# Earlier halves of two expert weight loads, and an unevenly spread last load, in a one-core attention and mixture-of-experts block

## The chip, the core and the metric

The kernel runs on one core of a Trainium2 chip. The core has TensorE (PE in the profile), VectorE (DVE), ScalarE (ACT), GpSimd (POOL) and SyncE (SP), and 16 DMA engines that carry all its transfers. SP does nothing here but wait and issue transfers. The metric is the device time of one execution in microseconds (us). The time before the change is the median of 3 runs.

## The reference, cut to what matters

```python
# D_MODEL = 1024, SEQ = 256, CTX = 256, 16 heads, 32 experts, top 4, float32
h  = modulate(rms_norm(x, g0), sh1, sc1)
y  = neighbourhood_attention(q, k, v, k_ctx, v_ctx, rpb) @ w_o
x  = x + g1 * rms_norm(y, norm_g[1])
h2 = modulate(rms_norm(x, norm_g[2]), sh2, sc2)

logits = h2 @ w_router + b_router              # 256 x 32
top_val, top_idx = lax.top_k(logits, 4)
gates = jax.nn.softmax(top_val)
for each expert e, for its rows xb of h2:      # w_gu[e]: 1024 x 2048, w_down[e]: 1024 x 1024
    gu   = xb @ w_gu[e] + b_gu[e]
    gate = minimum(gu[:, :1024], 7); up = clip(gu[:, 1024:], -7, 7)
    y_e  = ((up + 1) * gate * sigmoid(1.702 * gate)) @ w_down[e] + b_down[e]
moe[token] += gates[token, e] * y_e[row]
x = x + g2 * rms_norm(moe, norm_g[3])
```

All 32 experts' weights are read, 12 MB for each, whatever the routing is.

## The kernel before

**Stages.** Up to about 213 us the kernel computes the modulation vectors, the projections and the attention. Then come the output projection, the first residual (x1), the second norm, the router and the top 4 of each token. From 251 us on it runs the experts, one after the other, in blocks of 32 token slots. An expert has one or more blocks (47 in all). At the end the sum over the experts is normed and added to x1, which was kept in DRAM (`x1_kept`) meanwhile.

**Units and places.** An expert's weights are six units of 2048 KB, 16 KB on each of the 128 partitions: units 0 to 3 are `w_gu` (256 of its rows each), units 4 and 5 are `w_down` (512 rows each). They go through 11 places in turn: six in `warena`, four in `parena`, one in `work` (L311, `unit_at`). Unit u of expert e is written as soon as the unit that held the place has been used. Units of the same number share a semaphore, `unit_in[u]`, and SP waits for unit u of expert e-1 to land before it issues unit u of expert e (L431). So up to six units are under way.

**Expert 1.** Its first five units go to places that hold other things until the experts begin. Unit 2 is first in `parena`, words 0 to 4D (D is 1024). Unit 3 has `parena` from 12D to 16D: `qT`, the queries, in 12D to 14D, and x (later x1) in 14D to 16D. Unit 4 has `work` from 3D to 7D: the scaled residual in 3D to 5D, the squares in 5D to 6D, and small early tensors in 6D to 7D. When the queries are dead, their space is used for scratch: the turned shift vector `sh2T`, the router's weights `wr_sb`, `logits`, `eq`, `geq`, `member` and `begun`.

Some of these loads are made in halves of 1024 KB, 8 KB to a partition (`load_half`, listed in `HALVED`), since the halves of a place come free at different times. SP issues in this order: unit 3 of expert 0 and half 0 of unit 2 (L391, L393), units 0 and 1 in halves as the output projection goes through its weights (L401), x1 to DRAM (L404), half 1 of unit 2 (L406), unit 4 (L411), unit 3 (L419), then unit 5 and all later experts by `load_expert`. Unit 4 waits for `pos_ps` (TensorE has counted the members of each expert, L812), and unit 3 for `gates_ready` (L1430, the last use of the scratch).

**A block on TensorE** (`expert`, L874): bias matmuls, four groups of 16 matmuls on the gate-and-up units (L889), the sum of the block before (`combine`, L837), the next block's gather (L823), turns through the identity (L913, L918), then 32 `w_down` matmuls (L933): f = 0 to 3 on unit 4, f = 4 to 7 on unit 5, with a turn (L830) between. Such a matmul has two passes in the profile where both operands are float32, so 16 written matmuls of L933 are 32 rows there. For the last expert, 10 matmuls of the identity follow each gate-and-up unit but the last (L899); their result is not used.

**The end.** After unit 5 of expert 31, SP issues the load of `x1_kept` (L441). After the last L933 come ScalarE's copy of the result (L1159), a last `combine`, and then VectorE and ScalarE norm, scale and add (L1169 to L1504), and four stores (L445). VectorE begins that only when x1 is back.

## Time and profile before

| | before |
|---|---|
| time, median of 3 runs | 1197.0 us (1196.18 to 1199.81) |
| time of the profiled execution | 1198.39 us |
| its span, first to last instruction | 1196.6 us |
| mean granted clock of TensorE | 0.940 |
| TensorE matmul busy | 990.1 us, 83% of the span |
| DVE / ACT / POOL busy | 274.9 / 251.7 / 67.5 us |
| moved by the DMA engines | 456.68 MB, mean 382 GB/s |
| issued by SP | 437.19 MB in 42392 packets |

The profile is of one execution. Its page gives busy times, the span in 40 slices of 29.9 us with the rate of the DMA engines in each, and the chain of work that ended last. The trace behind it answers for any stretch: what each engine did, what it waited for, and, for a transfer, the time from issue to landing.

### The profile page before, as it was taken

The page shows a single profiled execution, that of the slowest core. Times are in us where ns is not written, and L with a number is a line of the kernel's source. Part 1 is how long each engine was busy: PE and PEld are TensorE (multiplying, and loading weights), DVE is VectorE, ACT ScalarE, POOL GpSimd, SP SyncE. Part 2 cuts the span into 40 slices and gives each one's busy share as a digit, 9 for nine tenths or more (in the row PEclk, how much of TensorE's full clock was granted, in tenths as well). Part 3 has the DMA queues.
Part 4 walks back from the last instruction along what each step waited for, and adds up shares of the span by engine and source line. Part 5 has one row for each costly group of instructions (what it writes and reads, how often), then busy time and mean ns, then how long its engine had stood idle before and what let it go on. Part 6 is the DMA issues. An engine that isn't in the chain of part 4 may idle for free.

```text
span 1196.6 us, 23159 instructions
## 1 busy us (share of the span) xinstructions
PE 990.1 (83%) x9438; PEld 459.0 (38%) x9438; DVE 274.9 (23%) x703; ACT 251.7 (21%) x495; POOL 67.5 (6%) x96
## 2 busy tenths in 40 slices
PE   7999999989966799999867856778998679866676
PEld 5887654544322244444322312232443224321233
DVE  1488564251100011111100100111121011100002
ACT  2531264232211122222211211121222112211112
POOL 0122046310000000000000000000000000000000
PEclk9999999999988899999988988998999889988878
DMA  8996883799999955999999999999999999999995
GB/s 355 398 359 216 202 308 147 260 387 426 428 429 427 427 241 205 428 427 426 428 427 428 428 427 428 427 426 428 426 428 427 427 429 406 427 428 428 427 427 243
DMA packets 47628, 456.68 MB, mean 382 GB/s; under 512 B 6053, under 2 KB 8101, under 8 KB 22377
## 3 DMA queue, kind: packets, MB, share of 16 engines
q1 hardware_dynamic: 42392, 437.19, 88.1%
q0 software_dynamic: 5168, 18.48, 4.5%
q8 instruction: 55, 0.90, 0.3%
q14 instruction: 13, 0.10, 0.0%
HBM read 453.56 MB, written 2.10 MB: 381 GB/s over the span
## 4 chain that ended last, share of the span: by engine, by line
DMA 52%; PE 40%; DVE 5%; issue 1%; ACT 1%; SPq 1%; DVEq 0%; POOL 0%; ACTq 0%
DMA parena<-in_w_down 25%; DMA warena<-in_w_down 24%; PE psum L889 14%; PE psum L933 8%; PE psum L694 3%; PE psum L837 2%; PE psum L823 2%; PE psum L580 2%; DMA h<-in_w_ada 2%; PE psum L666 1%; PE psum L711 1%; DMA warena<-in_w_ada_first 1%; PE psum L782 1%; DMA work<-in_w_ada 1%; DVE work L1259 1%
## 5 line engine op out<-in xcount | busy, mean ns | idle before, releaser
L889 PE MATMUL psum<-warena,work 128*32 128x512 f32 x1712 | 238.0, 691 | 81.3 <-DMA warena<-in_w_gu 81.3
L889 PE MATMUL psum<-parena,work 128*32 128x512 f32 x1040 | 141.9, 674 | 46.1 <-DMA parena<-in_w_gu 46.1
L1470 DVE TENSOR_SCALAR work<-psum 128x256 f32<-128x256 f32 x47 | 20.0, 425 | 645.9 <-PE psum L889 645.9
L889 PEld LDWEIGHTS psum<-warena,work 128*32 128x32 f32 x1712 | 57.5, 116 | 237.0 <-issue 133.4
L1149 ACT ACTIVATE work<-work 128x256 f32<-128x256 f32 x47 | 19.6, 416 | 502.3 <-DVE work L1470 502.3
L933 PE MATMUL psum<-warena,work 128*32 128x256 f32 x1664 | 104.0, 387 | 19.8 <-DMA warena<-in_w_down 12.2
L933 PE MATMUL psum<-parena,work 128*32 128x256 f32 x1152 | 72.6, 388 | 19.0 <-DMA parena<-in_w_down 13.6
L889 PEld LDWEIGHTS psum<-parena,work 128*32 128x32 f32 x1040 | 34.7, 114 | 138.2 <-issue 92.2
L933 PEld LDWEIGHTS psum<-warena,work 128*32 128x32 f32 x1664 | 49.3, 110 | 59.0 <-DMA warena<-in_w_down 13.7
L1149 ACT ACT_TABLE_LOAD x47 | 60.3, 1283 | 1.3 <-issue 0.5
L837 PE MATMUL psum<-work 32*128 32x256 f32 x768 | 56.0, 406 | 0.6 <-ACT work L1159 0.6
L837 PEld LDWEIGHTS psum<-work 32*128 32x128 f32 x768 | 35.5, 189 | 51.1 <-issue 49.8
L933 PEld LDWEIGHTS psum<-parena,work 128*32 128x32 f32 x1152 | 34.4, 111 | 46.8 <-DMA parena<-in_w_down 15.4
L823 PE MATMUL psum<-h,work 128*32 128x256 f32 x768 | 51.4, 385 | 0.7 <-DVE work L1401 0.7
L1401 DVE TENSOR_SCALAR work<-slot_no,pos 128x32 f32 (+1 forms) x96 | 18.6, 239 | 137.1 <-issue 137.0
L889 PE MATMUL psum<-work 128*32 128x512 f32 x256 | 35.3, 671 | 11.2 <-DMA work<-in_w_gu 11.2
L1159 ACT COPY work<-psum 128x256 f32<-128x256 f32 x47 | 17.5, 372 | 107.0 <-PE psum L933 107.0
L1156 ACT COPY work<-psum 128x256 f32<-128x256 f32 x47 | 17.5, 372 | 92.7 <-PE psum L830 92.7
L1151 ACT COPY work<-psum 128x256 f32<-128x256 f32 x47 | 17.5, 372 | 76.6 <-PE psum L913 76.6
L580 PE MATMUL psum<-parena,warena 128*128 128x256 f32 x128 | 29.5, 382 | 1.0 <-DVE parena L1201 1.0
L823 PEld LDWEIGHTS psum<-h,work 128*32 128x32 f32 x768 | 20.0, 109 | 24.7 <-issue 15.3
L1464 DVE TENSOR_SCALAR work<-slot_no,pos,gates 128x128 f32 x94 | 28.4, 344 | 0.6
(220 smaller groups left out, 1067.3 us busy)
## 6 DMA issues: line engine op xcount, KB each, us to landing
warena<-in_w_gu SPq DMA_DIRECT2D x66, 2048.0 KB, 29.3
parena<-in_w_gu SPq DMA_DIRECT2D x46, 2048.0 KB, 29.3
warena<-in_w_down SPq DMA_DIRECT2D x36, 2048.0 KB, 29.3
parena<-in_w_down SPq DMA_DIRECT2D x23, 2048.0 KB, 29.3
work<-in_w_gu SPq DMA_DIRECT2D x12, 2048.0 KB, 29.3
work<-in_w_down SPq DMA_DIRECT2D x5, 2048.0 KB, 24.9
warena<-in_w_ada_first SPq DMA_DIRECT2D x16, 512.0 KB, 15.0
warena<-in_w_qkv SPq DMA_DIRECT2D x4, 2048.0 KB, 27.5
```

The lines of the kernel that those rows point to most:

```text
L580: mm = pe.matmul(q_at(n), wq_sb[:, k, n * P:(n + 1) * P], hT[:, k, 0:SEQ], start=False, stop=(k == KC - 1), skip_group_check=True)
L694: mm = pe.matmul(psum[:, kv_bank(blk, j), :], lhsT, rhs, start=(k == 0 and i == 0), stop=(k == KC - 1 and i == 2))
L823: mm = pe.matmul(xg_at[part_rows(q), :], sel[:, t, :], h2[:, t, q * PW:(q + 1) * PW], start=(t == 0), stop=(t == TT - 1))
L837: mm = pe.matmul(moe_acc(t)[:, q, :], selT[part_rows(q), t * P:(t + 1) * P], y_sb[part_rows(q), :], start=False, stop=last, skip_group_che ...
L889: mm = pe.matmul(gate_up[part_rows(q)], xgT[:, k % PC, k // PC, :], gate_and_up(unit[k // 2][:, k % 2 * GU:(k % 2 + 1) * GU], q), start=Fa ...
L933: mm = pe.matmul(y_at[part_rows(q), :], hidT[:, f % 2, f // 4 * 2 + f % 4 // 2, :], unit[down][:, c0:c0 + PW], start=(f == 0), stop=(f == ...
L1149: act.activation(sig_sb, gate_sb, ACT.Sigmoid, scale=ALPHA).then_inc(sig_ready, 1)
L1151: act.copy(hidT, turned(hidT_at)).then_inc(hidT_sb, 1)
L1156: act.copy(xgT, turned(xgT_at)).then_inc(xgT_sb, 1)
L1401: ins = dve.tensor_scalar(sel[:, t, :], slot_no[:, bass.ds(j0 + 1, SLOTS)], pos[:, t, bass.ds(e, 1)], None, ALU.is_equal)
L1464: ins = dve.tensor_scalar(sel_gate[:, t], slot_no[:, bass.ds(j0 + 1, SLOTS)].unsqueeze(1) .to_broadcast([P, PARTS, SLOTS]), pos[:, t, bass ...
L1470: dve.tensor_scalar(gate_sb, psum[:, GATE_UP, 0:PW], LIMIT, None, ALU.min).then_inc(swiglu, 1)
```

## The change

It has four parts.

- **Scratch.** `sh2T`, `wr_sb`, `logits`, `eq`, `geq`, `member` and `begun` leave the place of the queries. They now lie in `work` (`logits` in `gates`), above places of early tensors that are dead by then.
- **Halves.** Units 3 and 4 of expert 1 are loaded in halves. Half 0 of unit 3 (the queries' place) is issued when expert 0's unit 3 has landed, ahead of the halves of units 0 and 1. Half 1 follows when x1 is in DRAM. Half 0 of unit 4 waits for `h2_ready`, half 1 for the gates.
- **Last unit.** Unit 5 of expert 31 is loaded in two halves by columns, each in seven transfers: one of rows 0 to 79 and six of eight rows each. Each half has a semaphore of its own, and TensorE waits for half 0 ahead of f = 4 and for half 1 ahead of f = 6.
- **Identity matmuls.** After f = 3 of the last expert, TensorE makes four more matmuls of the identity (8 passes). Their result is not used.

```diff
-        sh2T = parena[:, 12 * D:13 * D]...
-        begun = parena[0:1, 12 * D:12 * D + 256]...
-        eq, geq = (parena[:, 13 * D + i * 256:13 * D + (i + 1) * 256]...
-        wr_sb = parena[:, 13 * D + 256:13 * D + 512]...
+        sh2T = work[:, 4 * D:5 * D].rearrange("p (k n) -> p k n", k=KC)
+        late_at = 7 * D - 800
+        wr_sb = work[:, late_at:late_at + 256]...
+        logits = gates
...
-        HALVED = ((0, 1), (1, 0), (1, 1), (1, 2))
+        SPREAD = 80
+        LAST_LOADS = 1 + (P - SPREAD) // 8
+        HALVED = ((0, 1), (1, 0), (1, 1), (1, 2), (1, 3), (1, 4))
...
             sp.wait_ge(unit_in[2], landed(0, 2))
             load_half(sp, 1, UNITS, 2, 0)
+            sp.wait_ge(unit_in[3], landed(0, 3))
+            load_half(sp, 1, UNITS, 3, 0)
             for u in range(2):
...
             load_half(sp, 1, UNITS, 2, 1)
 
-            sp.wait_ge(h2_ready, TT)
-            sp.wait_ge(pos_ps, 1)
-            sp.wait_ge(unit_in[4], landed(0, 4))
-            load_unit(sp, 1, UNITS, 4)
-
             sp.wait_ge(x1a_ready, 2 * TT)
             sp.wait_ge(squares, TA + 4 * TT)
             sp.wait_ge(x1_out, 16)
+            load_half(sp, 1, UNITS, 3, 1)
+
+            sp.wait_ge(h2_ready, TT)
+            sp.wait_ge(unit_in[4], landed(0, 4))
+            load_half(sp, 1, UNITS, 4, 0)
+            sp.wait_ge(pos_ps, 1)
             sp.wait_ge(blocks_ready, 1)
             sp.wait_ge(gates_ready, 1)
-            sp.wait_ge(unit_in[3], landed(0, 3))
-            load_unit(sp, 1, UNITS, 3)
+            load_half(sp, 1, UNITS, 4, 1)
...
-                    load_unit(sp, e, start, u)
+                    if (e, u) == (E - 1, UNITS - 1):
+                        rows = w_down[e, BANK:2 * BANK, :].rearrange("(p c) n -> p c n", c=4)
+                        for b in range(2):
+                            place = unit_at(start, u)[:, b * GU:(b + 1) * GU]
+                            src = rows[:, 2 * b:2 * b + 2, :].rearrange("p c n -> p (c n)")
+                            sp.dma_start(place[0:SPREAD], src[0:SPREAD]).then_inc(last_in[b], 16)
+                            for p in range(SPREAD, P, 8):
+                                sp.dma_start(place[p:p + 8], src[p:p + 8]).then_inc(last_in[b], 16)
...
-                        if f % 4 == 0:
+                        if last and f >= 4:
+                            if f % 2 == 0:
+                                pe.wait_ge(last_in[f // 2 - 2], 16 * LAST_LOADS)
+                        elif f % 4 == 0:
                             pe.wait_ge(unit_in[down], landed(e, down))
...
                         elif f == 3:
                             mm.then_inc(units_used, 1)
+                            if last:
+                                for i in range(4):
+                                    pe.matmul(psum[:, GATE_UP, 0:P], ident[:], ident[:], start=True, stop=True)
```

SP's transfers from half 0 of expert 1's unit 2 on, before (a row `128x2048` is a half, `128x4096` a whole unit; the second row holds the halves of units 0 and 1):

```order
L328 DMA parena<-in_w_gu 128x2048
L328 DMA warena<-in_w_gu 128x2048 x4
L404 DMA x1_kept<-parena 128x2x1024
L328 DMA parena<-in_w_gu 128x2048
L322 DMA work<-in_w_down 128x4096
L322 DMA parena<-in_w_gu 128x4096
```

and after the change:

```order
L335 DMA parena<-in_w_gu 128x2048 x2
L335 DMA warena<-in_w_gu 128x2048 x4
L413 DMA x1_kept<-parena 128x2x1024
L335 DMA parena<-in_w_gu 128x2048 x2
L335 DMA work<-in_w_down 128x2048 x2
```

The first row now has a second half, that of unit 3, ahead of the four in `warena`; its other half stands ahead of unit 4, and the whole unit 3 at the end is gone.

SP's last rows, before (the first load is unit 4 of expert 31, the second unit 5):

```order
L322 DMA parena<-in_w_down 128x4096
L342 ISA
L322 DMA warena<-in_w_down 128x4096
L439 TENSOR_LOAD first_block
L439 ISA x2
L342 ISA
L441 DMA warena<-x1_kept 128x2x1024
```

and after:

```order
L325 DMA parena<-in_w_down 128x4096
L349 ISA
L446 DMA warena<-in_w_down 80x2048
L448 DMA warena<-in_w_down 8x2048 x6
L446 DMA warena<-in_w_down 80x2048
L448 DMA warena<-in_w_down 8x2048 x6
L457 TENSOR_LOAD first_block
L457 ISA x2
L349 ISA
L459 DMA warena<-x1_kept 128x2x1024
```

One transfer has become 14, and x1 comes back behind them in the queue.

TensorE in the last block's `w_down` part, before (two turns of the hidden rows, f = 0 to 3, a turn, f = 4 to 7):

```order
L913 MATMUL psum<-ident,work 128x128 x2
L918 MATMUL psum<-ident,work 128x128 x2
L933 MATMUL psum<-parena,work 32x256 x16
L926 REGISTER_ALU
L830 MATMUL psum<-ident,work 128x128 x2
L933 MATMUL psum<-warena,work 32x256 x16
```

and after:

```order
L931 MATMUL psum<-ident,work 128x128 x2
L936 MATMUL psum<-ident,work 128x128 x2
L954 MATMUL psum<-parena,work 32x256 x16
L962 MATMUL psum<-ident 128x128 x4
L944 REGISTER_ALU
L848 MATMUL psum<-ident,work 128x128 x2
L954 MATMUL psum<-warena,work 32x256 x16
```

The four identity matmuls stand between f = 3 and the turn.

## Rows read from the trace of the kernel before

**Rows 1.** The page: the rate in 40 slices of the span
```profile
GB/s 355 398 359 216 202 308 147 260 387 426 428 429 427 427 241 205 428 427 426 428 427 428 428 427 428 427 426 428 426 428 427 427 429 406 427 428 428 427 427 243
```

**Rows 2.** Stretches: length, busy us and instructions per engine, clock, DMA share, GB/s
```profile
221.00:226.00 5.00, 5.00 (x18) 2.61 (x18) 3.61 (x9) 1.71 (x6) 0.38 (x1) 1.00 0.04 16
226.00:237.00 11.00, 11.00 (x39) 5.69 (x38) 1.42 (x3) 1.86 (x5) 3.09 (x2) 1.00 0.85 280
...
324.00:416.00 92.00, 59.46 (x552) 19.64 (x548) 9.23 (x31) 10.28 (x19) 0.00 (x0) 0.85 1.01 427
...
437.00:463.00 26.00, 25.51 (x316) 11.12 (x312) 5.49 (x18) 6.61 (x12) 0.00 (x0) 1.00 0.00 1
463.00:1180.00 717.00, 575.83 (x6125) 225.09 (x6116) 97.86 (x320) 116.92 (x213) 0.00 (x0) 0.93 1.00 425
```

**Rows 3.** SP's issues in order of time: start, us, what
```profile
225.28 11.45 SPq L328 DMA_DIRECT2D warena<-in_w_gu  x4
239.37 0.38 SPq L404 DMA_DIRECT2D x_kept<-parena  x1
243.33 0.33 SPq L328 DMA_DIRECT2D parena<-in_w_gu  x1
245.99 0.33 SPq L322 DMA_DIRECT2D work<-in_w_down  x1
250.40 0.33 SPq L322 DMA_DIRECT2D parena<-in_w_gu  x1
253.05 0.33 SPq L322 DMA_DIRECT2D warena<-in_w_down  x1
```

**Rows 4.** Time to landing of loads issued at 210.7, 225.3 to 236.4, 250.4, 253.0
```profile
DMA to landing us min/median/max: 10.8/10.8/10.8
...
DMA to landing us min/median/max: 5.0/5.1/5.2
...
DMA to landing us min/median/max: 10.5/10.5/10.5
...
DMA to landing us min/median/max: 12.8/12.8/12.8
```

**Rows 5.** The tile x1_kept: its store (least) and its load back (most)
```profile
L441 SPq DMA_DIRECT2D warena<-x_kept x1: 383/383/383, 1154.2 to 1154.2; - x1
...
DMA to landing us min/median/max: 4.8/17.7/30.7
```

**Rows 6.** Timeline, TensorE at the expert with many blocks: start, us, what [idle before <-releaser]
```profile
404.42 3.52 PE L889 MATMUL psum<-warena,work 128*32 128x512 f32 x16 [2.86 <-DMA warena<-in_w_gu]
...
414.21 2.28 PE L933 MATMUL psum<-parena,work 128*32 128x256 f32 x32 [0.91 <-DMA parena<-in_w_down]
```

**Rows 7.** Timeline of the last block
```profile
1170.44 2.50 PE L899 MATMUL psum<-ident 128*128 128x128 f32 x20
...
1177.85 1.93 PE L933 MATMUL psum<-parena,work 128*32 128x256 f32 x32 [0.24 <-ACT work L1151]
...
1179.71 0.50 PE L830 MATMUL psum<-ident,work 128*128 128x128 f32 x2
...
1182.53 3.59 PE L933 MATMUL psum<-warena,work 128*32 128x256 f32 x32 [2.31 <-DMA warena<-in_w_down]
...
1187.90 1.48 DVE L1484 TENSOR_TENSOR h<-psum,g_row 128x512 f32<-128x512 f32 x2 [11.01 <-PE psum L837]
```

**Rows 8.** Stretches around the last unit's landing, columns as in rows 2
```profile
1178.00:1180.00 2.00, 2.00 (x34) 1.07 (x27) 0.00 (x0) 0.28 (x1) 0.00 (x0) 1.00 0.92 381
1180.00:1182.00 2.00, 0.22 (x2) 0.03 (x1) 0.00 (x0) 0.37 (x1) 0.00 (x0) 1.00 0.46 193
1182.00:1184.00 2.00, 1.48 (x16) 0.79 (x20) 0.00 (x0) 0.00 (x0) 0.00 (x0) 0.63 0.36 147
1184.00:1186.00 2.00, 2.00 (x24) 0.59 (x13) 0.00 (x0) 0.00 (x0) 0.00 (x0) 0.52 0.02 8
```

**Rows 9.** SP's first issues, one behind the other
```profile
2.67 2.13 SPq L354 DMA_DIRECT2D warena<-in_w_ada_first  x4
```

More of the change, by code:

```diff
@@ L107, in build @@
         x1T = parena[:, 2 * D:4 * D].rearrange("p (k n) -> p k n", k=KC)
-        sh2T = parena[:, 12 * D:13 * D].rearrange("p (k n) -> p k n", k=KC)
-        begun = parena[0:1, 12 * D:12 * D + 256].rearrange("p (e n) -> p e n", e=E)
-        eq, geq = (parena[:, 13 * D + i * 256:13 * D + (i + 1) * 256]
-                   .rearrange("p (t k e) -> p t k e", t=TT, k=TOPK) for i in range(2))
         hT_hi_r, hT_lo_r = (a[:].rearrange("p (k n) -> p k n", k=KC) for a in (hT_hi_r, hT_lo_r))
@@ L180, in build @@
         pick = sb("pick", [3 * E, SLOTS], BF16)
-        wr_sb = parena[:, 13 * D + 256:13 * D + 512].rearrange("p (k e) -> p k e", k=KC)
         early_at = [6 * D]
@@ L210, in build @@
         context_min, negmax, psumexp, rsum = (early(PAIRS * TT, 2) for _ in range(4))
-        logits = parena[:, 13 * D + 768:13 * D + 768 + TT * E].rearrange("p (t e) -> p t e", t=TT)
         top8 = sb("top8", [P, TT, 8])
@@ L219, in build @@
         g4 = sb("g4", [P, TT, TOPK])
-        member = (parena[:, 13 * D + 896:13 * D + 896 + TT * E // 2].bitcast(BF16)
+        gates = sb("gates", [P, TT, E])
+        sh2T = work[:, 4 * D:5 * D].rearrange("p (k n) -> p k n", k=KC)
+        late_at = 7 * D - 800
+        wr_sb = work[:, late_at:late_at + 256].rearrange("p (k e) -> p k e", k=KC)
+        geq, eq = (work[:, late_at + i * 256:late_at + (i + 1) * 256]
+                   .rearrange("p (t k e) -> p t k e", t=TT, k=TOPK) for i in range(2))
+        begun = work[0:1, late_at + 512:late_at + 768].rearrange("p (e n) -> p e n", e=E)
+        member = (work[:, late_at + 768:late_at + 800].bitcast(BF16)
                   .rearrange("p (t e) -> p t e", t=TT))
-        gates = sb("gates", [P, TT, E])
+        logits = gates
         pos = sb("pos", [P, TT, E])
@@ L235, in build @@
         x1_out, x1_back = sem("x1_out"), sem("x1_back")
+        last_in = [sem(f"last_in{b}") for b in range(2)]
         const_ready = sem("const_ready")
@@ L324, in load_half @@
         def load_half(sp, e, start, u, c):
-            src = (w_gu[bass.ds(e, 1), 2 * u * P:2 * (u + 1) * P, :]
-                   .rearrange("o (p c) n -> (o p) c n", c=2))
-            sp.dma_start(unit_at(start, u)[:, c * GU:(c + 1) * GU], src[:, c, :]).then_inc(unit_in[u], 16)
+            if u < GU_UNITS:
+                src = w_gu[e, 2 * u * P:2 * (u + 1) * P, :].rearrange("(p c) n -> p c n", c=2)[:, c, :]
+            else:
+                at = (u - GU_UNITS) * BANK
+                src = (w_down[e, at:at + BANK, :]
+                       .rearrange("(p c) n -> p c n", c=4)[:, 2 * c:2 * c + 2, :].rearrange("p c n -> p (c n)"))
+            sp.dma_start(unit_at(start, u)[:, c * GU:(c + 1) * GU], src).then_inc(unit_in[u], 16)
         def landed(e, u):
@@ L431, in load_expert @@
                     sp.wait_ge(unit_in[u], landed(e - 1, u))
-                    load_unit(sp, e, start, u)
+                    if (e, u) == (E - 1, UNITS - 1):
[6 more added lines that the diff above has]
+                                sp.dma_start(place[p:p + 8], src[p:p + 8]).then_inc(last_in[b], 16)
+                    else:
+                        load_unit(sp, e, start, u)
             sp.wait_ge(blocks_ready, 1)
```

## The prediction

> **What bounds the kernel now.** I read the rate of the DMA engines in the 40 slices first [rows 1]. From the tenth slice on it stands at 426 to 429 GB/s nearly everywhere, which is as fast as this core's weights ever come, with a dip at 241 and 205 and a smaller one at 406. Then the stretches [rows 2]. From 324 to 416 us the weights bound the kernel: DMA share 1.01, TensorE 59.46 of 92 us. From 437 to 463 us nothing is moved: an expert with several blocks holds the places, and TensorE bounds alone. From 463 to 1180 us the share is 1.00 again at 425 GB/s.
>
> A start of that stream that comes earlier must therefore get through the pause at 437 us to be worth anything. It does if the expert with many blocks starts on the word of a load. The timeline shows it: its first block waits 2.86 us for a gate-and-up unit at 404.42 and 0.91 us for unit 5 at 414.21 [rows 6], and from there TensorE works without a gap until it frees the places. So the pause moves with the loads ahead of it, and all that follows moves with the pause. One unit of 2048 KB (2.10 MB) at 427 GB/s is 4.91 us, a half 2.46 us.
>
> Ahead of the stream lies a hole: from 221 to 226 us the share is 0.04 [rows 2], since the next halves wait for the output projection until 225.28 [rows 3].
>
> At the end, unit 5 lands when TensorE has waited 2.31 us. The last 32 passes of L933 then take 3.59 us, where the 32 before took 1.93 us [rows 7]. The granted clock tells why: 1.00 up to 1182, then 0.63 and 0.52 [rows 8], so it fell to the lower of its two levels, 1.2 GHz, after an idle wait. And the DMA engines don't end together: after 1180 us their share is 0.46 and 0.36, then 0.02 [rows 8].
>
> **Scratch and halves.** VectorE, ScalarE and TensorE make the same scratch operations on other addresses, so I cost them at nothing. What changes is one issue. Half 0 of expert 1's unit 3 waits only for expert 0's unit 3, which lands at 210.7 + 10.8 = 221.5 [rows 4]. An isolated half takes 5.0 to 5.2 us to landing [rows 4], so it lands at about 226.6, of which the moving is 2.46 us, in the hole. SP would otherwise stand idle until 225.28, so it blocks nobody; the first half behind it starts at 225.28 as before.
>
> After x1 is formed, before: half 1 of unit 2 at 243.33, unit 4 (two halves' worth) at 245.99, unit 3 (two) at 250.40, unit 5 at 253.05 [rows 3]. After: half 1 of unit 2 at 243.33, half 1 of unit 3 when x1 is stored, 239.37 + 4.8 = 244.2 [rows 3, 5], half 0 of unit 4 right behind it, half 1 of unit 4 with the gates at 250.40. So three halves are queued by 246 as before, but one half instead of two at 250.40. Would the queue run dry? The load of 250.40 landed at 260.9, which becomes 258.4; the next one, issued at 253.05, took 12.8 us [rows 3, 4]. Of an isolated half's 5.1 us, 5.1 - 2.46 = 2.6 us is not moving, so that load can move from 255.7 at the latest, while the queue has work until about 258.4 - 2 = 256. It doesn't run dry, and everything behind is early by one half. **Gain 2.46 us**, if all of it passes (bounds: nothing, and 2.9 if the earlier start at 244.2 also fills some of the slack before 250).
>
> In 324 to 416 us TensorE has 32.5 us to spare [rows 2], so it isn't the next bound there, and in 463 to 1180 us it has 141 us.
>
> **The end.** Everything from 404 us on is earlier by the same 2.46 us, so I take this part in the old profile's time. Three things change.
>
> First, the identity matmuls. 20 passes take 2.50 us [rows 7], so 8 passes cost 1.00 us, and they lie on TensorE's path: the turn of 1179.71 comes at 1180.71, and f = 4 is ready at 1181.2. Nothing hides this. They keep TensorE busy where it used to wait.
>
> Second, the landing. One DMA engine moves 427 / 16 = 26.7 GB/s, so a row of 8 KB takes 0.307 us. After 1180 us, 193 x 2 + 147 x 2 + 8 x 2 = 696 KB are moved [rows 8]. With a share near one half, this is the work of eight engines: 87 KB each, 3.3 us, while the other eight ended shortly before 1180 (share 0.92 in 1178 to 1180). So half the engines run some 3.5 us behind. Before, each engine moves 16 half-rows of unit 5 (8 KB each). If a transfer of eight rows takes one row on each of eight engines, these get 2 x (5 + 6) = 22, and the others 2 x 5 = 10. That is 12 x 0.307 = 3.7 us of difference. If the eight are the leading ones, both groups end together: the late group at 1182.5 - 6 x 0.307 = 1180.7, the leading one at 1182.5 - 3.5 + 6 x 0.307 = 1180.8. The first half is there at 1182.5 - 11 x 0.307 = 1179.1.
>
> How a transfer is split is on a page: by the Trainium skill, "DMA: Bandwidth & Descriptors", section "Why a DMA increments its semaphore by 16 and not by 1", a transfer of eight rows issued from SP runs on the eight lowest-numbered engines, and one of 80 rows on all 16. No row of the trace shows an engine's number; by that rule alone the sum is as I made it, if the lowest eight lead.
>
> Third, what TensorE does. Half 0 is there (1179.1) before f = 4 is ready (1181.2), half 1 (1180.8) before f = 6 (1182.2). TensorE no longer waits, so the clock has no idle stretch after which to fall, and the 32 passes take 1.93 us instead of 3.59. They end at 1181.2 + 1.93 = 1183.1 instead of 1182.53 + 3.59 = 1186.1. **Gain 3.0 us.** The bounds: 1.3 us if the clock falls all the same (1181.2 + 3.59 = 1184.8), and 3.5 if the eight passes cost half of what I took.
>
> Even if the transfers of eight rows spread evenly over all engines, half 1 lands at 1182.5, the last 16 passes end at 1183.5, and 2.6 us are gained. The uneven spread is thus worth 0.4 us here, where the halves and the identity matmuls are worth the rest.
>
> SP issues 14 transfers instead of one. Unit 5 goes out just ahead of the load of x1, which is issued at 1154.2 [rows 5], so at about 1153. Four in a row took 2.13 us [rows 9], 0.53 each, so some 7.5 us: all are out by about 1161, while unit 5 begins to move after 1172 (4.91 us before it ends). Behind them is the load of x1, which took 30.7 us to landing [rows 5] and landed at about 1185. With the groups even it ends earlier, at 1180.8 + 2.46, so about 1183.5 with its landing. VectorE needs it at 1187.90 - 3.0 = 1184.9 [rows 7]. That is close, but not late.
>
> **Sum.** 2.46 + 3.0 = 5.4 us. The profiled execution has a span of 1196.6 us and a time of 1198.39, 1.8 us outside it; its span becomes 1191.2. The median of the runs, 1197.0, becomes **1191.6 us**. A measurement of this kernel can tell about 0.3%, 3.6 us, from no change.
>
> **Rivals.** (A) *The eight rows go to engines that lag.* Every number above stands but for the landing: half 0 at 1182.5 - 5 x 0.307 = 1181.0, half 1 at 1182.5 + 6 x 0.307 = 1184.4. TensorE ends f = 5 at 1182.2 and waits 2.2 us, about as long as before (2.31), so the clock falls and 16 passes take half of 3.59: the end is at 1186.2, as before. Only the early half is left: 1194.5. For it: nothing in the trace says which eight get the rows. Against it: 22 rows would then have been given to the wrong group, or to a mixed one, and I have no row for that either. I hold it at one in seven.
>
> A rule speaks for this rival: the Trainium skill, "DMA: Bandwidth & Descriptors", section "Latency and other measured facts", says that DMA engines 7 and 15 are usually slower than the others. Engine 7 would be among the lowest eight, and half 1 waits for the last engine of all; by it the time is that of this rival, and 0.04 of this rival's chance is for it. The rows show a lag of about half the engines, not of two, so I don't take it as the likeliest.
>
> (B) *The early half doesn't get through.* It starts at 221.5, when some engines still finish older loads, and if it pushes the four halves, the store of x1 (share 0.85 from 226 to 237) and so the issue that waits for this store, or if the queue does run dry at 255, the gain of the first part is 0 to 1.2 us. Against it are the 2.6 us worked out above and 1.2 us of slack in 226 to 237. With nothing gained there: 1197.0 - 3.0 = 1194.0.
>
> (C) *Slower: the eight-row transfers crowd on fewer engines.* With m engines each of these has 10 + 96/m rows of 8 KB: 22 for eight, 34 for four, 58 for two, 106 for one, where 16 were moved before. On leading engines half 1 lands at 1182.5 - 3.5 + (n - 16) x 0.307: 1184.5 for four, 1191.9 for two, 1206.6 for one. With 1.8 us for the last passes and 2.46 gained early, the kernel is about even at four, 5 us slower at two (1202), and 20 us slower at one (1217). So it decides below four. Nothing in the trace excludes it, since every large load here has 128 rows.
>
> (D) *Neither part works*, A and B at once: 1196 to 1197, no change.
>
> **How the numbers follow.** The forecast (5.4 us, or with its bounds 4 to 6.5) 0.62; A 0.14; B 0.10; C 0.04; D 0.04; a larger gain than 6.5 us, with the early start at 244.2 filling slack as well, 0.06. The range goes from 1197.0 - 7 = 1190.0 (a little lower for the spread of the runs, 1189.7) up past A and B to 1195.0. Faster by over 0.3% means below 1193.4: the forecast, the larger gain, and a few of A and B where they lose only part, 0.74. Within 0.3%: the rest of A and B, and D, 0.22. Slower: C, 0.04.
>
> **What would show it.** In the new profile a load of `in_w_gu` is issued at about 221.5 and the share in 221 to 226 rises to about a half. The unit behind (issued at 253.05) lands at about 263.4 instead of 265.9. The waits at 404.42 and 414.21 come 2.5 us earlier, and so does the restart after the pause. At the end the last 32 passes of L933 (there L954) take 1.9 us with no wait ahead and a clock of 1.00, and the share of the DMA engines falls from 0.9 to 0 within a microsecond or two. A wait of 2 us ahead of f = 6 with a share of one half behind it would mean A, the restart at its old time B, and a landing after 1184 C.

## The result

The changed kernel takes 1202.28 us (median of 19 runs, 1198.88 to 1207.5) where the kernel before takes 1197.99 us (19 runs beside it, 1194.68 to 1201.67). The ratio is 1.0043, 95% interval 1.0032 to 1.0055. It is slower by about 5 us (4.3 between the two medians); the forecast was faster by 5.4 us. The profiled execution of the changed kernel took 1206.19 us, 3.9 above its median, so its end shows the loss somewhat larger than it usually is.

| | before | after |
|---|---|---|
| time of the profiled execution, span | 1198.39, 1196.6 us | 1206.19, 1203.4 us |
| TensorE matmul busy | 990.1 us | 994.0 us |
| mean granted clock | 0.940 | 0.935 |
| moved by the DMA engines, mean rate | 456.68 MB, 382 GB/s | 456.68 MB, 379 GB/s |

First the early part. The stretches of [rows 2] in the profile after, with the same columns:

```profile
221.00:226.00 5.00, 5.00 (x15) 2.43 (x15) 3.61 (x9) 1.68 (x5) 0.64 (x1) 1.00 0.64 220
250.00:324.00 74.00, 70.90 (x816) 29.41 (x820) 18.86 (x55) 16.26 (x29) 0.00 (x0) 0.98 1.01 424
324.00:416.00 92.00, 62.24 (x592) 21.63 (x584) 9.24 (x31) 11.94 (x21) 0.00 (x0) 0.85 1.01 428
```

SP's issues there, which answer to [rows 3], and the restart after the pause:

```profile
225.02 11.45 SPq L335 DMA_DIRECT2D warena<-in_w_gu  x4
239.11 0.38 SPq L413 DMA_DIRECT2D x_kept<-parena  x1
243.07 1.41 SPq L335 DMA_DIRECT2D parena<-in_w_gu  x2
244.58 5.84 SPq L335 DMA_DIRECT2D work<-in_w_down  x2
252.80 0.35 SPq L325 DMA_DIRECT2D warena<-in_w_down  x1
...
461.95 3.93 SPq L325 DMA_DIRECT2D warena<-in_w_gu  x3
```

The hole is filled: the share in 221 to 226 us is 0.64 instead of 0.04, from a half issued at 220.0 that took 5.2 us to landing. The next unit, issued at 252.80, landed 9.6 us later, at 262.4 instead of 265.9. TensorE, at the two waits of [rows 6], and all it does then, is 2.3 to 2.4 us earlier:

```profile
402.13 3.48 PE L907 MATMUL psum<-warena,work 128*32 128x512 f32 x16 [2.75 <-DMA warena<-in_w_gu]
...
411.77 2.27 PE L954 MATMUL psum<-parena,work 128*32 128x256 f32 x32 [0.72 <-DMA parena<-in_w_down]
```

The restart is 2.5 us earlier (461.95 for 464.42), and the issue of expert 31's last unit 3 us earlier (1150.19 for 1153.21). Up to here the kernel is ahead. Then the end, the timeline of the last block, which answers to [rows 7]:

```profile
1180.91 3.44 PE L954 MATMUL psum<-parena,work 128*32 128x256 f32 x32 [6.03 <-DMA parena<-in_w_down]
1184.27 1.16 PE L962 MATMUL psum<-ident 128*128 128x128 f32 x8
1185.27 0.40 PE L848 MATMUL psum<-ident,work 128*128 128x128 f32 x2
...
1186.34 1.07 PE L954 MATMUL psum<-warena,work 128*32 128x256 f32 x16 [0.67 <-DMA warena<-in_w_down]
1190.45 1.61 PE L954 MATMUL psum<-warena,work 128*32 128x256 f32 x16 [3.04 <-DMA warena<-in_w_down]
```

and stretches of the same end, columns as before (DMA share and GB/s last), which answer to [rows 8]:

```profile
1168.00:1170.00 2.00, 1.57 (x15) 1.38 (x13) 0.00 (x0) 0.00 (x0) 0.00 (x0) 1.00 1.09 410
1170.00:1172.00 2.00, 1.88 (x16) 0.42 (x16) 0.00 (x0) 0.00 (x0) 0.00 (x0) 1.00 1.02 229
...
1176.00:1178.00 2.00, 0.00 (x0) 0.00 (x0) 0.00 (x0) 0.00 (x0) 0.00 (x0) 0.80 0.90 186
1182.00:1184.00 2.00, 2.00 (x24) 0.90 (x16) 0.00 (x0) 0.00 (x0) 0.00 (x0) 0.50 0.77 180
1186.00:1188.00 2.00, 1.07 (x16) 0.42 (x16) 0.00 (x0) 0.07 (x1) 0.00 (x0) 1.00 0.57 201
```

The DMA engines stay busy (share 1.02), but from 1170 us on they move 229 and then 180 to 200 GB/s instead of 427. It begins when the first engines come to the divided unit, and it hits what is queued ahead of it too: unit 4, a whole unit of 128 rows, took 35.5 us to landing, while the unit before it took 29.7:

```profile
DMA to landing us min/median/max: 35.5/35.5/35.5
```

The trace's packet records, one for each row of a unit or a half, say where the time went. A row of 8 KB of the divided unit took 0.62 us on average. The first one starts at 1169.13, and the eight leading engines had their share of unit 4 landed by then or soon after (1169.7 to 1170.7). The other eight still had rows of 16 KB of unit 4 to move, and from 1170.7 on these took 1.36 us each instead of 0.61; their shares landed from 1176.7 to 1180.8. TensorE waits 6.03 us for unit 4, where the prediction had no wait, then 0.67 for half 0 and 3.04 for half 1. The last of the `w_down` passes end at 1192.1 instead of 1186.1. While TensorE waited for unit 4 the clock fell: it was 0.50 from 1178 to 1184 us, and the 32 passes on that unit took 3.44 us.

### The profile page after: what moved, and what is told of

Same layout as the page of the kernel before. It is cut to its first block, busy times and chain, and to the rows that moved or that the text cites. A ratio compares the mean times of both kernels' runs of the same rounds, so it can differ in the third digit from the quotient of the medians.

```text
span 1203.4 us, 23189 instructions
## 1 busy us (share of the span) xinstructions
PE 994.0 (83%) x9446; PEld 462.4 (38%) x9446; DVE 275.0 (23%) x703; ACT 252.1 (21%) x495; POOL 67.7 (6%) x96
## 2 busy tenths in 40 slices
DMA packets 48155, 456.68 MB, mean 379 GB/s; under 512 B 6196, under 2 KB 8244, under 8 KB 22520
## 3 DMA queue, kind: packets, MB, share of 16 engines
q1 hardware_dynamic: 42920, 437.19, 88.4%
## 4 chain that ended last, share of the span: by engine, by line
DMA 54%; PE 37%; DVE 5%; issue 1%; ACT 1%; SPq 1%; DVEq 0%; POOL 0%; ACTq 0%
DMA warena<-in_w_down 26%; DMA parena<-in_w_down 24%; PE psum L907 13%; PE psum L954 8%; PE psum L712 3%; PE psum L855 2%; PE psum L598 2%; PE psum L841 2%; DMA h<-in_w_ada 2%; PE psum L684 1%; PE psum L729 1%; DMA warena<-in_w_ada_first 1%; PE psum L800 1%; DMA work<-in_w_ada 1%; DVE work L1283 1%
## 5 line engine op out<-in xcount | busy, mean ns | idle before, releaser
L954 PE MATMUL psum<-warena,work 128*32 128x256 f32 x1664 | 104.4, 387 | 18.8 <-DMA warena<-in_w_down 11.5
L855 PE MATMUL psum<-work 32*128 32x256 f32 x768 | 58.9, 424 | 0.5 <-ACT work L1183 0.5
```

What stands on the lines that cost most here:

```text
L855: mm = pe.matmul(moe_acc(t)[:, q, :], selT[part_rows(q), t * P:(t + 1) * P], y_sb[part_rows(q), :], start=False, stop=last, skip_group_che ...
L954: mm = pe.matmul(y_at[part_rows(q), :], hidT[:, f % 2, f // 4 * 2 + f % 4 // 2, :], unit[down][:, c0:c0 + PW], start=(f == 0), stop=(f == ...
```

## The experiments

All are edits of the changed kernel unless said. The diffs are cut: `LAST_LOADS`, the number of transfers that TensorE waits for, follows each division and isn't shown, and where another division of the last unit is shown with plus lines alone, they stand in place of the three lines that `even_halves` removes. The lines of the three probes are additions. Times are ratios to the kernel before, with their intervals; a difference in us is worked out from the ratios. What is read from a profile is of one execution. An "entrance of the memory", in the expectations, is one of the ports of the rule under "The rows".

**The two parts apart.** `early_alone` has the scratch and the early halves, and the end as it was before:

```diff
-                    if (e, u) == (E - 1, UNITS - 1):
...
-                    else:
-                        load_unit(sp, e, start, u)
+                    load_unit(sp, e, start, u)
...
-                            if last:
-                                for i in range(4):
-                                    pe.matmul(psum[:, GATE_UP, 0:P], ident[:], ident[:], start=True, stop=True)
```

> The last unit is loaded whole again and the four identity matmuls are gone; what stays of the change is the scratch and the halves of units 3 and 4 of expert 1. If the early part gives what the changed kernel's trace shows in its middle (restart after the pause 2.4 us earlier), this is faster than the kernel before by 2.4 to 3 us, ratio 0.9975 to 0.998, and the last 32 passes take 3.6 us at the lower clock as before. If the early part also pays for what it gains later (a rival: the slow end has to do with where the stream stands), the gain is gone: ratio 1.000 or above.

Measured: 0.9976 (0.9966 to 0.9986), 1194.02 us for 1196.36. The early part gives 2.9 us by the ratio (1.7 to 4.1), as the theory had it. One thing is not as expected, in its timeline:

```profile
1177.54 0.50 PE L839 MATMUL psum<-ident,work 128*128 128x128 f32 x2
1180.49 1.93 PE L942 MATMUL psum<-warena,work 128*32 128x256 f32 x32 [2.45 <-DMA warena<-in_w_down]
```

TensorE waited 2.45 us there, a little longer than the 2.31 of [rows 7], and the 32 passes took 1.93 us, not 3.59, with the granted clock at 1.00. An idle wait of this length doesn't always bring the clock down.

`tail_alone` is the kernel before with the changed end, its diff the lines on `last_in`, `SPREAD` and L962 of the change.

> The kernel before with the changed end alone (80 rows and eight-row transfers, two semaphores, identity matmuls), scratch and halves as before. If the two parts of the change add up, it is slower than before by what the changed kernel lost (5 us) plus what early_alone gained (2.9 us): ratio 1.0065 to 1.008. If the early part and the end disturb each other, it is within 0.3% of before.

Measured: 1.0082 (1.0061 to 1.0102). The end alone costs 9.8 us of 1196.9. Together the parts make 0.9976 x 1.0082 = 1.0058, just above what both together show (1.0032 to 1.0055) and well within what the two intervals allow. Within the noise they add up.

**Which part of the end.** `even_halves` keeps the two semaphores, the rows of 8 KB and the identity matmuls, but each half is one transfer:

```diff
-                            sp.dma_start(place[0:SPREAD], src[0:SPREAD]).then_inc(last_in[b], 16)
-                            for p in range(SPREAD, P, 8):
-                                sp.dma_start(place[p:p + 8], src[p:p + 8]).then_inc(last_in[b], 16)
+                            sp.dma_start(place, src).then_inc(last_in[b], 16)
```

> As the changed kernel, but each half of the last unit is one transfer over all 128 rows. Theory (the row sets of the uneven transfers make the stream slow from the moment they begin): the rate stays at 427 GB/s to the end, unit 4 lands 29.3 us after its issue, the last matmuls take 1.9 us without a long wait, and the time is 5 us below before (ratio 0.9957). Rival (rows of 8 KB, the two semaphores or the longer queue make the end slow): the rate halves as in the changed kernel, unit 4 lands after 35 us, ratio above 1.002.

Measured: 0.9969 (0.9960 to 0.9979), 3.7 us faster than before. The slow end is gone, so the division of the rows is its cause; TensorE waits only for half 1, and for less than a microsecond:

```profile
1180.53 1.07 PE L952 MATMUL psum<-warena,work 128*32 128x256 f32 x16 [0.86 <-DMA warena<-in_w_down]
```

A row of 8 KB of the last unit took 0.31 us on average. But it is only 0.8 us better than `early_alone`, where I had expected 2 or more, and the intervals overlap.

`many_128` queues 16 transfers, each of all 128 rows:

```diff
+                            for c in range(0, GU, 256):
+                                sp.dma_start(place[:, c:c + 256], src[:, c:c + 256]).then_inc(last_in[b], 16)
```

> As even_halves, but each half goes in eight transfers of 128 rows x 1 KB, so 16 transfers are queued where the changed kernel has 14. If the number of queued transfers makes the end slow, unit 4 lands after 33 us or more and the ratio is above 1.001. If not, the end is as in even_halves or a little slower for the short rows, ratio 0.997 to 0.999.

Measured: 0.9962 (0.9949 to 0.9976). The number of transfers is no cause.

`one_48` has no transfer of eight rows at all:

```diff
-                            for p in range(SPREAD, P, 8):
-                                sp.dma_start(place[p:p + 8], src[p:p + 8]).then_inc(last_in[b], 16)
+                            sp.dma_start(place[SPREAD:P], src[SPREAD:P]).then_inc(last_in[b], 16)
```

> As the changed kernel, but rows 80 to 127 of each half are one transfer on all engines (3 rows each) instead of six of eight rows. If the eight-row transfers cause the whole slowdown, the time is that of even_halves, ratio about 0.997. By the times alone of 80 rows (4.8 us where the engines' own rate gives 4.1) and of 48 rows (4.35 for 3.5) it is 1 to 3 us slower than even_halves: ratio 0.998 to 0.9995. If the 80-row transfer is the cause, it is as slow as the changed kernel, 1.004.

Measured: 1.0033 (1.0020 to 1.0045), 7.7 us above `even_halves`. I had expected at most 3: the eight-row transfers are not the main thing, and what is worst is already there with 80 and 48 rows on all engines.

`strided_8` takes every sixth row instead of eight neighbours:

```diff
-                            for p in range(SPREAD, P, 8):
-                                sp.dma_start(place[p:p + 8], src[p:p + 8]).then_inc(last_in[b], 16)
+                            for p in range(6):
+                                sp.dma_start(place[SPREAD + p:P:6], src[SPREAD + p:P:6]).then_inc(last_in[b], 16)
```

> As the changed kernel, but each eight-row transfer takes every sixth row of rows 80 to 127 instead of eight neighbours. Theory (neighbouring rows share entrances of the memory, and engines that wait there hold up all behind them): the rate before the end rises clearly above the 180 to 230 GB/s of the changed kernel, unit 4 lands nearer to 30 us than to 35, ratio 0.998 to 1.001. Rival (transfers on eight engines are dear in themselves): no change, ratio 1.003 to 1.005.

Measured: 1.0046 (1.0034 to 1.0058), as the rival had it. TensorE did wait less for unit 4 (3.16 us, not 6.03), but the 80-row transfers were still there, as `one_48` shows, so this run tells little about the eight-row ones.

**The rows.** `two_64` and `step_64` differ in nothing but which 64 rows go together:

```diff
+                            for p in range(0, P, 64):
+                                sp.dma_start(place[p:p + 64], src[p:p + 64]).then_inc(last_in[b], 16)
```

```diff
+                            for p in range(2):
+                                sp.dma_start(place[p:P:2], src[p:P:2]).then_inc(last_in[b], 16)
```

> As even_halves, but each half of the last unit is two transfers of 64 rows, rows 0 to 63 and rows 64 to 127, each on all engines. Theory (each entrance of the memory takes what one DMA engine delivers, and rows 0 to 63 lie behind one half of the entrances, rows 64 to 127 behind the other): the rate falls to about 215 GB/s in each transfer, unit 4 lands late, the ratio is 0.998 to 1.003, slower than step_64 by over 2 us. Rival (any transfer of fewer than 128 rows is slow): as slow as step_64.

> As two_64, with the same number of transfers, rows and bytes, but one has the even rows and one the odd rows. Theory: each transfer reaches all entrances, the rate stays above 350 GB/s and the ratio is that of even_halves, 0.996 to 0.998. Rival (fewer than 128 rows is slow in itself): as two_64.

Measured: `two_64` 1.0039 (1.0024 to 1.0053), `step_64` 0.9966 (0.9953 to 0.9979). Same bytes, rows, sizes, engines and number of transfers, and 8.7 us between them. The stretches of `two_64`:

```profile
1168.00:1170.00 2.00, 2.00 (x24) 0.73 (x20) 0.34 (x2) 0.00 (x0) 0.00 (x0) 1.00 0.98 221
1170.00:1172.00 2.00, 2.00 (x34) 1.07 (x28) 1.41 (x5) 0.42 (x1) 0.00 (x0) 1.00 1.00 197
```

and of `step_64`:

```profile
1168.00:1170.00 2.00, 1.54 (x17) 1.03 (x19) 0.00 (x0) 0.00 (x0) 0.00 (x0) 1.00 0.96 410
1170.00:1172.00 2.00, 2.00 (x28) 0.77 (x22) 0.50 (x2) 0.04 (x1) 0.00 (x0) 1.00 1.03 434
```

Blocks of 64 neighbours run at half the rate, at the full share of the engines. By the packet records a row of 8 KB took 0.58 us on average in `two_64` and 0.31 in `step_64`. The Trainium skill states a rule that gives this, "SBUF — State Buffer", section "Door 1: The DMA port swizzle": there are 16 ports, the partition divided by 4, modulo 8, picks the pair, and whether the partition is 64 or above picks the one of the two. The trace agrees: rows 0 to 63 reach 8 of 16 ports, and the rate was 221 and 197 GB/s, about half of 427.

One thing stays open in all these runs. A row is chosen at its place in DRAM and at its partition at once, so no run tells a crowd where the rows are read from one where they are written. That it is the receiving side rests on the rule; its figures were on record before `behind_probe` ran, and the table below shows how far they came true.

**The price of a division.** `alone_probe` is `even_halves` with ten sets of loads after the last store, each waited for alone:

```diff
+            sp.dma_start(dst, src).then_inc(alone, 16)
+            sp.wait_ge(alone, 16)
+            sp.dma_start(dst[0:SPREAD], src[0:SPREAD]).then_inc(alone, 16)
+            sp.wait_ge(alone, 32)
...
```

> As even_halves, with ten sets of loads added after the last store, each waited for before the next, rows of 8 KB, only for their times from issue to landing; the time of the kernel grows by some 50 us. An even half of 128 rows took 5.1 us alone, 2.46 of it moving. Theory 1, the DMA engines alone count (0.307 us a row on each): 80 rows 4.1 us, 64 rows 3.8, 48 rows 3.5, 8 rows 2.9, six of 8 rows 4.5 to 5, in either choice of rows. Theory 2, the rows share fewer entrances of the memory when they lie side by side: 80 and 64 rows 5.1 us, 48 rows (80 to 127) up to 5.1, 8 neighbouring rows about 3.8, six of 8 neighbouring rows 6 to 10, six of 8 rows six apart close to theory 1. Theory 3, a transfer on fewer than all engines has a high price of its own: six of 8 rows are slow in either choice of rows, 64 and 80 rows are not.

SP's issues, in order of time: 128, 80, 64, 48 and 8 rows, six of 8 neighbours, six of every sixth row, four of every fourth row of 0 to 31, four of 8 neighbours of these, and eight rows of 2 KB:

```profile
1190.36 0.34 SPq L468 DMA_DIRECT2D warena<-in_w_down  x1
1195.45 0.35 SPq L470 DMA_DIRECT2D warena<-in_w_down  x1
1200.28 0.53 SPq L472 DMA_DIRECT2D warena<-in_w_down  x1
1205.16 0.32 SPq L474 DMA_DIRECT2D warena<-in_w_down  x1
1209.51 0.32 SPq L476 DMA_DIRECT2D warena<-in_w_down  x1
1212.16 1.96 SPq L479 DMA_DIRECT2D warena<-in_w_down  x6
1219.17 4.09 SPq L482 DMA_DIRECT2D warena<-in_w_down  x6
1225.13 2.64 SPq L485 DMA_DIRECT2D warena<-in_w_down  x4
1229.61 1.30 SPq L488 DMA_DIRECT2D warena<-in_w_down  x4
1234.74 0.27 SPq L490 DMA_DIRECT2D warena<-in_w_down  x1
```

The difference of two starts is a set's time. 128 rows took 5.09 us, 80 rows 4.83, 64 rows 4.88, 48 rows 4.35, 8 rows 2.65. So 64 rows cost nearly what 128 do, where the engines' own rate gave 3.8: theory 2, but for 8 rows, which came cheaper than its 3.8. With several eight-row transfers, count from the last issue: four of neighbours took 1234.74 - 1229.61 - 1.30 = 3.8 us, four of every fourth row 1.8 us. Rows that aren't neighbours take SP about 0.6 us an issue instead of 0.3, so part of this is only that they are issued further apart: the whole sets took 5.13 and 4.48 us. The packet records leave that out: a row took 0.64 us on average in the four of neighbours and 0.41 in the four of every fourth row (0.77 and 0.44 in the sets of six). So the first do crowd, and the second hardly.

`lag_probe` is `even_halves` with tiny loads behind the last unit:

```diff
+            sp.dma_start(lag_sb[0:1, 0:16], w_down[0, 0:1, 0:16]).then_inc(lag[0], 16)
+            sp.dma_start(lag_sb[0:2, 16:32], w_down[0, 0:2, 0:16]).then_inc(lag[1], 16)
+            sp.dma_start(lag_sb[0:4, 32:48], w_down[0, 0:4, 0:16]).then_inc(lag[2], 16)
+            sp.dma_start(lag_sb[0:8, 48:64], w_down[0, 0:8, 0:16]).then_inc(lag[3], 16)
+            sp.dma_start(lag_sb[0:16, 64:80], w_down[0, 0:16, 0:16]).then_inc(lag[4], 16)
```

> As even_halves, with five tiny loads (1, 2, 4, 8 and 16 rows of 64 bytes) queued right behind the last unit, into a tile of their own. Each lands when the last of the engines that carry it has done what is queued before. If the engines that carry an eight-row transfer lead, its landing comes 2 to 4 us before that of the 16-row one; if some of them lag, the two land within 1 us of each other, and the steps from 1 to 2 to 4 rows tell how many.

The profile gives a time to landing for the 16-row load alone (28.0 us), so I took the 31 packets of 64 bytes from the trace's packet records. Their starts, in us:

```
1172.28 .29 .31 .39 .40 .40 .41 .41 .42 .43 .44 .46 .57 .58 .70 .85 .86 .87 .89  1173.48 .50
1175.86 .89  1176.01 .39 .85  1177.14 .15 .52 .56 .57
```

21 packets are early and 10 late, by 3 to 5 us. If the eight-row load runs on the lowest eight engines, engine 0 has five packets, engine 1 four, engines 2 and 3 three each, 4 to 7 two each, and 8 to 15 one each. The ten late ones stand as six alone and two pairs, eight engines in all. This fits two late engines among 4 to 7 and six among 8 to 15. The trace's semaphore events say the same without counting packets: of the eight engines of the eight-row load six landed by 1174.2 and two at 1177.9 and 1178.3, of the 16 of the last load eight by 1174.4 and eight from 1176.5 to 1178.5. So the lag is there and as large as I had read it from [rows 8], and the eight that would get more rows are six leading and two lagging ones. That they are the lowest eight rests on the rule cited in the prediction; the counts agree with it. The lag isn't the same in every execution, though. Between the eighth and the ninth engine to land the last whole unit lay 2.4 us in the profile of before and 0.9 in that of `early_alone`.

**The identity matmuls.** `even_halves_noid`:

```diff
-                            if last:
-                                for i in range(4):
-                                    pe.matmul(psum[:, GATE_UP, 0:P], ident[:], ident[:], start=True, stop=True)
```

> even_halves without the four identity matmuls. The second half of the last unit landed after TensorE was ready there, so the 1.0 us of the identity matmuls is hidden; they are worth something only if the clock falls without them. Clock theory: without them the last 16 passes take 1.6 us or more instead of 1.07 in some runs, and the time is 0.5 to 2 us above even_halves. Rival (they do nothing): ratio to before within 0.1% of that of even_halves, 0.9969.

Measured: 0.9962 (0.9949 to 0.9975), not to be told from 0.9969. In its timeline the last 16 passes took 1.07 us after a wait of 1.40. So the identity matmuls neither gain nor cost anything that the times show. One trace of them there is: in this profile the clock fell right after the last passes (0.53 in 1180 to 1182 us), and the `combine` behind them took 2.09 us, where it took 1.15 in `even_halves`.

**Uneven, with spread rows.** `uneven_spread` has the shares of the change, in rows that lie apart:

```diff
+                            for p in (0, 4, 1, 5, 2):
+                                sp.dma_start(place[p:P:8], src[p:P:8]).then_inc(last_in[b], 16)
+                            for p in (6, 3, 14, 11, 7, 15):
+                                sp.dma_start(place[p:P:16], src[p:P:16]).then_inc(last_in[b], 16)
```

> As the changed kernel in shares (5 rows of 8 KB on each of 16 engines and 6 more on each of eight, per half), but each transfer takes rows that lie 8 apart (16 rows, five transfers) or 16 apart (8 rows, six transfers), so that all entrances of the memory are reached. Theory (the entrances' share of the bytes is fixed by the rows, so moving rows to leading engines gains nothing, and costs only where rows crowd): far from the changed kernel's 1.004; not faster than even_halves, ratio 0.9965 to 0.9995, and a rate between 250 and 400 GB/s in the last unit. Rival 1 (the uneven share is sound and only the choice of rows spoilt it): faster than even_halves, ratio 0.9945 to 0.996, unit 5 landing 1.8 us earlier. Rival 2 (transfers of eight rows are dear in themselves): ratio above 1.002.

Measured: 1.0033 (1.0021 to 1.0044), which none but rival 2 had. So either small transfers are dear in themselves, or one that reaches 8 or 4 entrances at a time crowds there while it runs, however well the next one would complement it. `behind_probe` (`even_halves_noid` with loads after the last store) was made to tell these apart. It times one half in nine divisions, each behind two whole units:

```diff
...
+            sp.dma_start(dst, both).then_inc(alone, 16)
+            sp.dma_start(dst3, both).then_inc(alone, 16)
+            for rows in [slice(32 * b + r, 32 * b + 32, 4) for b in range(4) for r in range(4)]:
+                sp.dma_start(dst2[rows], half[rows]).then_inc(alone, 16)
+            sp.wait_ge(alone, 1072)
...
```

> even_halves without the identity matmuls, with nine sets added after the last store. Each set is two whole units (2 x 4.9 us of moving) and, queued behind them, one half (128 rows of 8 KB, 1 MB) in another division; the next set begins when all has landed. The time from set to set is 2.6 + 9.8 us and what the half takes to move. Entrance theory (rows p with the same value of (p div 4) mod 8, on the same side of 64, share one of 16 entrances; 0.307 us a row on each; a transfer does not overlap the next): one of 128 rows 2.5; two of 64 neighbours 4.9; two of 64 rows two apart 2.5; eight of 16 rows eight apart 4.9; eight of 16 neighbours up to 9.8; sixteen of 8 neighbours up to 19.7; sixteen of 8 rows four apart (each engine on an entrance of its own, but only eight engines) 4.9; 80 and 48 rows 4.9; 80 rows and six of 8 neighbours 9.8. Rival (a transfer on fewer than all engines, or many small ones, is dear in itself): sixteen of 8 rows cost the same in either choice of rows, far above 4.9, and eight of 16 rows too.

The first issue of each set, in SP's order of time:

```profile
1190.76 0.34 SPq L468 DMA_DIRECT2D warena<-in_w_down  x1
...
1206.03 0.33 SPq L473 DMA_DIRECT2D warena<-in_w_down  x1
...
1223.83 0.34 SPq L478 DMA_DIRECT2D warena<-in_w_down  x1
...
1239.26 0.33 SPq L483 DMA_DIRECT2D warena<-in_w_down  x1
...
1256.69 0.33 SPq L488 DMA_DIRECT2D warena<-in_w_down  x1
...
1275.06 0.35 SPq L493 DMA_DIRECT2D warena<-in_w_down  x1
...
1295.88 0.36 SPq L498 DMA_DIRECT2D warena<-in_w_down  x1
...
1313.33 0.34 SPq L503 DMA_DIRECT2D warena<-in_w_down  x1
...
1330.79 0.35 SPq L508 DMA_DIRECT2D warena<-in_w_down  x1
```

With the first set's 15.27 us taken as 12.8 + 2.46, the half's own time in each division is:

| the half (1 MB) as | set, us | the half | by the entrances | a row, mean |
|---|---|---|---|---|
| one of 128 rows | 15.27 | 2.46 | 2.5 | 0.31 |
| two of 64 neighbours | 17.80 | 5.0 | 4.9 | 0.58 |
| two of 64, every second row | 15.43 | 2.6 | 2.5 | 0.31 |
| eight of 16, every eighth row | 17.43 | 4.6 | 4.9 | 0.56 |
| eight of 16 neighbours | 18.37 | 5.6 | up to 9.8 | 0.64 |
| sixteen of 8 neighbours | 20.82 | 8.0 | up to 19.7 | 0.48 |
| sixteen of 8, every fourth row | 17.45 | 4.6 | 4.9 | 0.31 |
| 80 and 48 rows | 17.46 | 4.7 | 4.9 | 0.53 |
| 80 rows and six of 8 neighbours, as in the change | 18.4 | 5.6 | 9.8 | 0.52 |

(Nothing is issued behind the ninth set. Its last packet ends 18.01 us after its first issue, and in the first set the next issue came 0.41 us after the last packet; 18.4 is the sum. The last column is from the packet records.) Sixteen transfers of eight rows cost 4.6 us if each engine writes behind an entrance of its own, with rows of 0.31 us, which is the rate of eight engines, and 8.0 if they are neighbours. So transfers of eight rows are dear in themselves only in that eight engines carry them; rival 2 falls. And eight of 16 rows, every eighth, cost 4.6, with 16 engines and rows of 0.56 us: each transfer reaches eight entrances. Here four in a row reach the same eight; but in `two_64` and in `uneven_spread` the next transfer reaches the other entrances, and their rows took 0.58 and 0.55 us, so it doesn't fill the gap. By this `uneven_spread` was to be expected: five of its 16-row transfers are 5/8 x 4.6 = 2.9 us, and six of 8 rows on four entrances are 6 x 0.61 = 3.7 by the rule, so 6.6 us a half instead of 2.46, 8 us for the unit. Measured against `even_halves` it is 0.0064 x 1197 = 7.7 us. That the two agree so well is partly luck. The same working gives 2 x (5.0 - 2.46) = 5.1 us for `two_64`, 4.5 for `one_48` and 6.3 for the change, and their ratios give 8.7, 7.7 and 8.9. What it leaves out is what the crowd does to unit 4 and to the clock. The figures for neighbours were too high: successive transfers of neighbours do overlap in part.

## Why the prediction was wrong

- **The early half: right.** Hole filled, queue not dry, restart 2.5 us earlier; 2.46 us were forecast, 2.9 measured (`early_alone`). Its issue came at 220.0, not 221.5. Rivals B and D fall.
- **The landing of the last unit: wrong, and this turned the sign.** The step that failed is "a row of 8 KB takes 0.307 us" for any row on any engine. It holds for a transfer of all 128 rows, the only large kind that the trace of before has. In the changed kernel it was 0.62 us on average, and 0.31 with the same bytes in full rows (`even_halves`). By the rule, with 80 rows, most of them in 0 to 63, all 16 engines push at half the entrances, and with eight neighbours eight engines push at two. Unit 4, though ahead of it in every engine's queue, suffered too, since the lagging engines were still at it: their rows of 16 KB took 1.36 us each instead of 0.61, and it landed 6 us late. I had 1180.7 for the last landing, 1178.2 with the early gain; TensorE got it at 1190.45. The passes ended at 1192.1, where the forecast had 1183.1 - 2.46 = 1180.6: these 11.5 us in the profiled execution are the whole miss (10.5 us by the ratio).
- **The gain from an uneven share: none to be had in this way.** I had put 0.4 us on it. The lag of half the engines is real, if not of one size, but by the rule each entrance has to take the same bytes whoever carries them, and it takes about what one engine delivers. To move a row to a leading engine does not take it from the entrance. This follows from the rule and the prices in the table; no run here shows a row choice that gains from it.
- **The clock: a mis-sized term.** I counted 1.66 us (3.59 - 1.93) for the clock that no longer falls, since it fell in the profile of before. `early_alone` kept it after a longer wait, and `even_halves` is 0.8 us better than `early_alone`, not 2.6. One profiled execution showed one outcome of two. And in the changed kernel, which was to have no wait, it fell.
- **Identity matmuls:** 8 passes took 1.00 to 1.16 us at the upper clock, as forecast; their cost is hidden where half 1 lands later anyway.
- **Rival C** had the sign and a crowd, but the wrong place: I let it begin only with fewer than four engines. The crowd was, by the rule, at the receiving side, with all the engines at work. (Its "about even at four" engines is a slip: 1184.5 + 1.8 - 2.46 = 1183.8 against 1186.1 is 2.3 us faster.) The share of the engines near 1.0 at half the rate, in the profile after, tells the two apart at a glance. Rival A's condition is true for two of the eight engines, and it doesn't matter beside this. The row of the Trainium skill that it leant on ("DMA: Bandwidth & Descriptors", section "Latency and other measured facts") calls the slowness of engines 7 and 15 specific to software-generated descriptors. SP's queue stands in the profile as a hardware one (`hardware_dynamic`, 42920 packets), so that row did not speak for A.
- The issues of 14 transfers took 4.8 us (1150.19 to 1155.02), less than the 7.5 I allowed, and stood in nobody's way: x1, behind them, landed at 1192.9, and VectorE began its part at 1194.76.

The best version that I ran is any whose transfers take all 128 rows or every second one: `many_128` and `even_halves_noid` (0.9962), `step_64` (0.9966) and `even_halves` (0.9969) are not to be told apart, some 4 us below before and 9 below the changed kernel. The interval of `early_alone` (0.9976, 0.9966 to 0.9986) overlaps theirs, so a gain from the two semaphores at the end, beside that of the early part, is not shown.

## What to carry to other kernels

Before a load is divided by rows, ask which rows go together on the receiving side: keep all 128 in each transfer and divide by columns, or take every second row, but not a block of neighbours. A busy share near 1 with half the usual rate means that the transfers crowd (or that their rows are short: `many_128`, with rows of 1 KB, had 0.87 at 236 GB/s in 1176 to 1178 us), and a crowd delays what is still under way ahead of it as well. And a clock that fell in one profiled execution is one outcome: price it only after a second profile.

## What I had not expected of the hardware

- 64 neighbouring rows take as long as 128 (4.88 and 5.09 us alone; 5.0 instead of 2.46 for the two together behind a queue), and two halves that complement each other don't overlap.
- An idle wait of 2.45 us left the granted clock at its upper level in one profile, while one of 2.31 us was followed by the lower one in another.
- Late in the stream eight of 16 DMA engines were behind the others, by 3 to 5 us in `lag_probe`, six of them presumably among 8 to 15.
